# The first norm with its raw rows turned ahead of its factors, and the last output weights of layer 0 in halves of columns

## The diff under test

Three things are changed. In the first norm PE turns the rows of x as they come, after five large products that write nothing of use; ACT multiplies the turned rows with the gains into a buffer (first_turned, the space of xn); two small products with the identity spread the 256 factors over all partitions; DVE multiplies the buffer with them, one k at a time, and the first group of products of the projection waits for each k by itself. In the last block of layer 0, each expert's output weights come as two loads of 512 columns, first the four left halves and then the four right ones; the left half's product and combine stand ahead of the right half's product, and the residual sums are made half by half. In the last block of layer 1, the combine of the block before moves from between the chunks to both sides of the turn of the hidden values.

```diff
@@ -58,7 +58,7 @@
 
 
 
-TURNED_AT, ACT_AT, DVE_AT = {0: 0, 1: 4, 3: 8}, {0: 0, 1: 4, 3: 12}, {0: 0, 1: 4, 3: 6}
+TURNED_AT, ACT_AT, DVE_AT = {1: 5, 3: 9}, {1: 8, 3: 16}, {1: 8, 3: 10}
 NORM_PARTS = (1, 2, 1, 2, 2)
 NORM_AT = [sum(NORM_PARTS[:n]) + 1 for n in range(5)]
 COMB_END = [2 * (NBLK[0] - 1) + 4, 2 * (NBLK[0] - 1) + 4 + 2 * (NBLK[1] - 1) + 4]
@@ -241,6 +241,7 @@
         BETA, G, SP_, E1, T1, DCOL, DTOT, KF, TF, SSO, RSO = range(11)
 
 
+        first_turned = xn[:, :, :].rearrange("p t (k q) -> p (t k) q", q=T)
         s5w = yT[0:NS5, :, :].rearrange("p k t -> p (k t)").rearrange("p (n s) -> p n s", s=P)
         LRE, LIM, THE, TK, TR, TH, MAG, COS, SIN, DEN, NRE, CRE, CIM, TMP, VEC = range(15)
         s5dt = yT[0:NS5, 7, 250:252]
@@ -523,6 +524,10 @@
                 slot = V_AT[l, e][0]
                 sp.dma_start(ring_v[:, slot, :, :], w_expert_out[l][e].rearrange("(k p) n -> p k n", k=2)).then_inc(v_in[slot], 16)
 
+            def load_half_v(e, h):
+                slot, cols = V_AT[0, e][0], slice(h * 512, (h + 1) * 512)
+                sp.dma_start(ring_v[:, slot, :, cols], w_expert_out[0][e].rearrange("(k p) n -> p k n", k=2)[:, :, cols]).then_inc(raw_in if h else v_in[slot], 16)
             def load_block_v(b):
                 for q, e in enumerate(BLOCKS[1][b]):
                     sp.wait_ge(v_in[q], V_AT[1, e][1] - 16)
@@ -565,8 +570,12 @@
                             load_chunk(0, follows[n])
                         if (b, c) == (NBLK[0] - 1, 0) or (0 < b < NBLK[0] - 1 and c == 0):
                             sp.wait_ge(y_ps, out_done_at(0, b - 1))
-                            for e in BLOCKS[0][b]:
+                            for e in BLOCKS[0][b] if b < NBLK[0] - 1 else ():
                                 load_expert_v(0, e)
+                            for h in range(2) if b == NBLK[0] - 1 else ():
+                                for e in BLOCKS[0][b]:
+                                    load_half_v(e, h)
                 else:
                     sp.wait_ge(y5_ps, NQ)
                     load_block_v(0)
@@ -857,18 +866,13 @@
                 for k in range(4):
                     a.activation(xT[:, k, t * P:(t + 1) * P], bank[2 * t][:, k * P:(k + 1) * P], ACT.Copy, scale=gains[:, n, k:k + 1]).then_inc(xT_act, 1)
 
-            def norm_b(n):
-                for b in range(2):
-                    act.wait_ge(xT_ps, TURNED_AT[n] + b + 1)
-                    for k in (2 * b, 2 * b + 1):
-                        dst, src = xT[:, k, :], bank[b][:, (k % 2) * T:(k % 2) * T + T]
-                        if n == 0:
-                            dst, src = in_time(dst), in_rows(src)
-                        a.activation(dst, src, ACT.Copy, scale=gains[:, n, k:k + 1]).then_inc(xT_act, 1)
             norm_a(0)
             act.wait_ge(gain_in, 16)
-            norm_b(0)
+            act.wait_ge(ssq_ok, NT)
+            for k in range(KD):
+                act.wait_ge(xT_ps, k // 2 + 1)
+                a.activation(first_turned[:, k, :], bank[k // 2][:, (k % 2) * T:(k % 2) * T + T], ACT.Copy, scale=gains[:, 0, k:k + 1]).then_inc(xT_act, 1)
             act.wait_ge(par_in, 16 * N_PAR)
             a.activation(s5dt, s5dt, ACT.Exp).then_inc(s5_dt, 1)
             act.preload_act_table_set("silu_and_others")
@@ -1113,18 +1117,17 @@
                 dve.wait_ge(rstd_ok, NORM_AT[n] + t)
                 v.tensor_scalar(xn[:, t, :], res[:, t, :], rstd[:, n, t:t + 1], None, ALU.mult).then_inc(xn_ok, 1)
 
-            def norm_b(n):
-                for b in range(2, 4):
-                    dve.wait_ge(xT_ps, TURNED_AT[n] + b + 1)
-                    for k in (2 * b, 2 * b + 1):
-                        dst, src = xT[:, k, :], bank[b][:, (k % 2) * T:(k % 2) * T + T]
-                        if n == 0:
-                            dst, src = in_time(dst), in_rows(src)
-                        v.tensor_scalar(dst, src, gains[:, n, k:k + 1], None, ALU.mult).then_inc(xT_dve, 1)
-            norm_a(0)
-            dve.wait_ge(gain_in, 16)
-            norm_b(0)
+            mean_square(0)
+            dve.wait_ge(xT_ps, 5)
+            factors = gate[:, 0, 0:T]
+            for t in range(NT):
+                v.tensor_copy(factors[:, t * P:(t + 1) * P], bank[4][:, t * P:(t + 1) * P]).then_inc(xn_ok, 1)
+            dve.wait_ge(xn_ok, 2)
+            for k in range(KD):
+                dve.wait_ge(xT_act, k + 1)
+                v.tensor_tensor(in_time(xT[:, k, :]), in_rows(first_turned[:, k, :]), in_rows(factors), ALU.mult).then_inc(xT_dve, 1)
             dve.wait_ge(par_in, 16 * N_PAR)
             dve.wait_ge(cw_ps, 1)
             v.tensor_copy(convw[:, :], bank[7][:, 0:TAPS * 12]).then_inc(cw_ok, 1)
@@ -1802,15 +1805,16 @@
                             dve.wait_ge(more_step[l], n * STEPS + PART1)
                             v.tensor_tensor(pick[:, 0, :], pick[:, 0, :], pick_part[:, :], ALU.add).then_inc(more_step[l], 1)
                     dve.wait_ge(more_step[l], MORE * STEPS)
-                for t in range(NT):
-                    for h in range(2):
-                        dve.wait_ge(comb_ps, COMB_END[l] - 3 + 2 * t + h)
-                        r_ = res[:, t, h * 512:(h + 1) * 512]
-                        ins = v.tensor_tensor(r_, r_, bank[4 + 2 * t + h][:, :], ALU.add)
-                        if h == 0:
-                            c.mark(ins)
-                        else:
-                            ins.then_inc(res_ok, 1)
+                for i in range(4):
+                    h, t = (i % 2, i // 2) if l else (i // 2, i % 2)
+                    dve.wait_ge(comb_ps, COMB_END[l] - 3 + i)
+                    r_ = res[:, t, h * 512:(h + 1) * 512]
+                    ins = v.tensor_tensor(r_, r_, bank[4 + 2 * t + h][:, :], ALU.add)
+                    if h == 0:
+                        c.mark(ins)
+                    else:
+                        ins.then_inc(res_ok, 1)
 
             tile_rows(1, 0)
             router_groups(1, 1)
@@ -1860,14 +1864,18 @@
                     ins.then_inc(log_ps, 1)
 
             def first_norm():
-                pe.wait_ge(xn_ok, 2)
+                run_on(7, 5, ident[:, :].unsqueeze(1).to_broadcast((P, 4, P)))
+                pe.wait_ge(x_in, 16 * NT * LC)
                 for b in range(4):
                     for k in (2 * b, 2 * b + 1):
                         for t in range(NT):
-                            ins = nc.tensor.transpose(bank[b][:, (k % 2) * T + t * P:(k % 2) * T + (t + 1) * P], xn[:, t, k:D:KD], ident[:, :])
+                            ins = nc.tensor.transpose(bank[b][:, (k % 2) * T + t * P:(k % 2) * T + (t + 1) * P], res[:, t, k:D:KD], ident[:, :])
                     ins.then_inc(xT_ps, 1)
-                pe.wait_ge(xT_act, 4)
-                pe.wait_ge(xT_dve, 4)
+                run_on(7, 1, ident[:, :].unsqueeze(1).to_broadcast((P, 4, P)))
+                pe.wait_ge(rstd_ok, 1)
+                for t in range(NT):
+                    ins = mm(bank[4][:, t * P:(t + 1) * P], rstd[:, 0, t:t + 1].to_broadcast((P, P)), ident[:, :], start=True, stop=True)
+                ins.then_inc(xT_ps, 1)
 
             def w_here(key):
                 slot, n = W_AT[key]
@@ -2052,6 +2060,8 @@
                         for cc in range(2):
                             col = (2 * h + cc) * P
                             for k in range(KD):
+                                if (i, h, cc) == (0, 0, 0):
+                                    pe.wait_ge(xT_dve, k + 1)
                                 ins = mm(ps[:, cc * T:(cc + 1) * T], w[:, k, col:col + P], xT[:, k, :], start=(k == 0), stop=(k == KD - 1))
                     ins.then_inc(proj_ps, 1)
                     if (name, h) == ("sb_v", 0):
@@ -2251,7 +2261,8 @@
                                 pe.wait_ge(xs_dve, DVE_ALL)
                                 for m in range(2):
                                     read_weights(m)
-                        for t in (0, 1) if b == 1 and c == 3 else (c - 1,) if b > 1 and c in (1, 2) else ():
+                        late = l == 1 and b == NBLK[1] - 1
+                        for t in (0, 1) if b == 1 and c == 3 else (c - 1,) if b > 1 and c in (1, 2) and not late else ():
                             pe.wait_ge(ya_ok, 2 * n)
                             pe.wait_ge(pick_ok, n)
                             if (l, b, t) == (0, 1, 1):
@@ -2261,15 +2272,23 @@
                             table(b, 0)
                     extra = [spare_v(b, spare_q)] if SPARE[l] else []
                     outs = [in_block_v(b, q) if l else v_of(V_AT[l, e][0]) for q, e in enumerate(ours)]
+                    if late:
+                        pe.wait_ge(ya_ok, 2 * n)
+                        pe.wait_ge(pick_ok, n)
+                        combine(1 - par, False, False, [0]).then_inc(comb_ps, 1)
                     pe.wait_ge(hg_ok, n + 1)
                     turn_hidden().then_inc(t_ps, 1)
+                    if late:
```

(31 more changed lines are left out.)

## The computation

```python
def rmsnorm(x, g):
    xf = x.astype(jnp.float32)
    y = xf * lax.rsqrt(jnp.mean(xf * xf, axis=-1, keepdims=True) + RMS_EPS)
    return (y * g.astype(jnp.float32)).astype(x.dtype)

def even_mixer(h, w_in, conv_w, a_log, dt_bias, out_norm, w_out):
    proj = h @ w_in
    ...
    return y @ w_out

def hier_moe(h, w_rg, w_re, w_e_in, w_e_out):
    ...
    for e in range(N_EXPERTS):
        a, v = jnp.split(xt @ w_e_in[e], 2, axis=-1)
        y = y + gate[:, e:e + 1] * ((jax.nn.silu(a) * v) @ w_e_out[e]).astype(f32)
    return y.reshape(b, l, d).astype(h.dtype)

def reference(x, ...):
    h = x
    for layer in range(DEPTH):
        ...
        h = h + mixer(rmsnorm(h, ...))
        h = h + hier_moe(rmsnorm(h, ffn_norm[layer]), ...)
    return rmsnorm(h, final_norm)
```

## Where the time went without the edit

| what | before |
|---|---|
| median of 3 runs | 861.39 us (858.52 to 861.85) |
| the profiled execution's own time | 859.85 us |
| its span | 858.1 us |
| PE busy | 710.4 us (83%) |
| DVE, ACT, POOL busy | 314.1, 143.4, 173.5 us |
| DMA | 234.52 MB, mean 273 GB/s |
| loads of the input weights, issue to landing | 7.9 us the shortest, 9.7 us the median |
| issue of the first input weights | 4.96 us |
| issue of the output weights of the last block of layer 0 | 462.18 to 464.89 us, four loads |
| hidden's last chunk of that block begins | 470.95 us |

### Its profile

How to read it: one execution, slowest core, us unless ns; L and a number is a source line. 1 busy time by engine, 2 the same in 40 slices (tenths; PEclk the granted TensorE clock), 3 DMA queues, 4 the chain that set the end, 5 groups by cost and what they waited for, 6 DMA issues and landing times. The chain is left out here.

```text
span 858.1 us, 11318 instructions
## 1 busy us (share of the span) xinstructions
PE 710.4 (83%) x4417; PEld 375.3 (44%) x4417; DVE 314.1 (37%) x785; ACT 143.4 (17%) x295; POOL 173.5 (20%) x326
## 2 busy tenths in 40 slices
PE   3999988989998986788779566999899986766794
PEld 2888657866453521343433144545353221221221
DVE  2246164532245328254262289123733110111113
ACT  2112214422232110000000121103111010000001
POOL 5110015200054099800005437100000000000000
PEclk9999998999999996798899896999999998998889
DMA  7935220000789999999999941466398999999981
GB/s 250 308 106 188 99 99 2 1 1 1 293 338 293 410 377 369 411 395 399 410 407 408 395 150 43 171 271 245 126 409 304 411 408 409 409 410 408 408 339 51
DMA packets 82634, 234.52 MB, mean 273 GB/s; under 512 B 19216, under 2 KB 19344, under 8 KB 82448
## 3 DMA queue, kind: packets, MB, share of 16 engines
q1 hardware_dynamic: 82480, 233.47, 71.2%
q10 hardware_dynamic: 96, 0.26, 0.1%
HBM read 232.67 MB, written 1.05 MB: 272 GB/s over the span
## 5 line engine op out<-in xcount | busy, mean ns | idle before, releaser
L2155 PE MATMUL bank<-ring_w,xe 128*32 128x512 f32 (+1 forms) x1200 | 149.6, 624 | 28.2 <-DMA ring_w<-in_w_expert_in 27.9
L2196 PE MATMUL bank<-ring_v,act_gT 128*32 128x512 f32 (+1 forms) x416 | 60.6, 735 | 38.8 <-DMA ring_v<-in_w_expert_out 35.1
L2155 PEld LDWEIGHTS bank<-ring_w,xe 128*32 128x32 f32 x1200 | 36.8, 112 | 120.6 <-issue 119.9
L2204 PE MATMUL bank<-yrow,iota_slot 128*128 128x512 f32 x152 | 76.8, 632 | 4.0 <-issue 2.9
L638 POOL TENSOR_TENSOR rstd<-msq,neghalf 128x1 f32<-128x1 f32 (+1 forms) x8 | 5.7, 716 | 354.2 <-DVE msq L1110 333.1
L2055 PE MATMUL bank<-xT,ring_w 128*128 128x256 f32 x320 | 73.1, 392 | 1.9 <-issue 1.5
L1766 DVE TENSOR_TENSOR act_g<-act_a,bank 128x256 f32<-128x256 f32 x19 | 8.0, 420 | 173.7 <-ACT act_a L1008 173.7
L2055 PEld LDWEIGHTS bank<-xT,ring_w 128*128 128x128 f32 x320 | 62.9, 198 | 11.4 <-issue 1.9
L2371 PE MATMUL bank<-ring_w,xn 128*128 128x512 f32 x128 | 56.9, 600 | 0.0
L2204 PEld LDWEIGHTS bank<-yrow,iota_slot 128*128 128x128 f32 x152 | 27.2, 197 | 58.1 <-issue 57.8
L2196 PEld LDWEIGHTS bank<-ring_v,act_gT 128*32 128x32 f32 x416 | 15.5, 131 | 74.5 <-issue 73.1
(11 more groups left out here) (439 smaller groups left out, 1003.3 us busy)
## 6 DMA issues: line engine op xcount, KB each, us to landing
ring_w<-in_w_expert_in SPq DMA_DIRECT2D x32, 2048.0 KB, 15.9
ring_w<-in_w_expert_in SPq DMA_DIRECT2D x40, 1536.0 KB, 19.7
ring_v<-in_w_expert_out SPq DMA_DIRECT2D x47, 1024.0 KB, 14.7
ring_w<-in_w_expert_out SPq DMA_DIRECT2D x17, 1024.0 KB, 17.0
ring_w<-in_w_in_even SPq DMA_DIRECT2D x7, 2048.0 KB, 9.4
ring_w<-in_w_glu SPq DMA_DIRECT2D x4, 2048.0 KB, 16.2
ring_w<-in_w_out_even SPq DMA_DIRECT2D x2, 2048.0 KB, 7.8
ring_w<-in_w_expert_in SPq DMA_DIRECT2D x4, 1024.0 KB, 18.8
```

The costliest lines, as they stand in the source:

```text
L2155: ins = mm(bank[0][q * rows:(q + 1) * rows, :], xe[:, k, q * rows:(q + 1) * rows], w(k), start=(k == 0), stop=(k == KD - 1))
L2196: ins = mm(bank[2 + h][q * rows:(q + 1) * rows, :], act_gT[:, k, q * rows:(q + 1) * rows], w(k, h), start=(k == 0), stop=(k == 1))
L2204: ins = mm(bank[4 + 2 * t + h][:, :], pick[:, par, t * P:(t + 1) * P], yrow[:, h * 512:(h + 1) * 512], start=start, stop=stop)
```

## Timing with the edit

New time over old: 0.9873, so faster.

The kernel after the change takes 850.72 us (median of 6 runs, 847.7 to 853.42), beside 859.89 us before in 6 runs; the ratio is 0.9873, with a 95% interval from 0.9848 to 0.9898, which is 10.9 us less (8.8 to 13.1). The profiled execution took 853.18 us, its span is 851.5 us; it is one of the longer ones of its kernel, so the two traces differ by only 6.6 us.

The account below looks back on a forecast made before the run. The prediction took all three places to be on the path, with the blocks behind the first bound by PE. 6 + 4.2 + 1.4 = 11.6 us, from 861.4 to 849.8 us; it predicted 850.3 us, between 846.5 and 855.5.

Parts of the forecast that it names:

- The projection starts at 12.9 us and its first block, on a warm PE, ends near 27 (6 us less): First norm and projection: PE starts at 12.9 us, first block takes about 14 us, ending near 27 instead of 33.5.
- Nearly all of it reaches the end, as the mixer and the loads follow the projection: Behind the projection: blocks are bound by PE and expert loads wait for mixer steps, so nearly all 6 us reach the end.
- The way to the other side: Mixer's chain does not follow the projection's start, shorter-row loads push back the GLU's weights: 864 us; slower by over 0.5%: 0.02.
- The left half's product, the branch's gap and the left combine fall into the wait for the right halves (4.2 us less): End of layer 0: left halves land some 5 us earlier, their work is hidden; 4.5 us less, minus 0.3.
- The moved combine fills waits of 0.95 and 0.57 us (1.4 us less): Last block of layer 1: moved combines fill the waits of 0.95 and 0.57 us around the turn, 1.4 us less.
- the second term: End of layer 0, output weights in halves: 4.2 us less.
- the third: Last block of layer 1, combines moved around the turn: 1.4 us less.

## Looking back

### Why the prediction came out where it did

The main cause of the measured 10.9 us (8.8 to 13.1) is the first norm. With its change alone the kernel took 852.84 instead of 861.07 us, 7.2 us less (4.6 to 9.8). In the traces before and after the projection begins at 13.07 instead of 17.87 us and its first block takes 14.64 instead of 15.63 us, so that it ends 5.8 us earlier.

**The projection starts at 12.9 us and its first block, on a warm PE, ends near 27 (6 us less): right in its first and larger part.** It began at 13.07 us, held by the first weights as the prediction had it, and the block ended at 27.71 us. Of the 6 us the prediction had 5.0 from the earlier start, and 4.8 came. The rest, 1.6 us from an already warm PE, is not shown to be the change's: PE turned x in 1.93 and 1.95 us where large products kept it busy until x was there, and in 3.50 us where they were left out, but the first block with the old norm took 15.63 and 15.46 us in two traces and 14.05 us in three. Without the large products the block ended at 29.6 instead of 27.5 us and the kernel gained 4.5 (2.7 to 6.3) instead of 7.2 us (4.6 to 9.8), one pair of traces and two intervals that overlap. The trace of before has one of the long blocks; against the mean end of the five old traces, 32.6 us, the block ends 4.9 us earlier and not 5.8. In the trace without the products such a long block begins largely at half clock: the granted clock was 0.59 in its first 4.2 us and 1.00 behind. The Trainium skill, page "TensorE: Matmul & The Clock Gate", section "What's actually happening", says that a gate passes half of the clock until PE has been active. These two stretches agree.

**Nearly all of it reaches the end, as the mixer and the loads follow the projection: right.** The load of the output projection's weights, which waits for a step of the projection, was issued at 70.00 instead of 75.80 us, the same 5.8 us. Over the five traces with the old first norm and the three with the new one, the first block's end moved by 4.4 us and the last hidden chunk of layer 0 by 4.6 us on average. Single traces differ by up to 3.7 us over that stretch of equal code (435.0 to 438.7 us), so one pair of them says little. The way to the other side did not come either: the loads in halves were not slow enough to push back what follows, for the first weights of the GLU were issued 1.98 us behind the last hidden chunk's begin before and after (472.93 and 468.36 us).

**The left half's product, the branch's gap and the left combine fall into the wait for the right halves (4.2 us less): wrong, this is the step that failed.** From the last hidden chunk to the last residual sum it took 22.17 instead of 22.92 us, 0.75 us less. The left halves were there 4.8 us earlier than the whole weights, near the forecast 5, but the work on them took PE 10.2 us (product 3.64, gap 2.88, combine 3.75 us), and the right halves were there at most 6.2 us behind the left ones, by 478.0 us; PE came to them at 482.0. The prediction never added this work up. By its own rows half the product (2.8), the gap (2.63) and half the combine (1.8) make 7.3 us, already more than the 5 us of wait that were to hide them. The larger part of the delay is the branch. With the halves alone, and with extra products that keep PE busy ahead of the left one, the combine came 6.6 us behind the product's begin, though that product took 2.41 and 1.92 us instead of 3.64. When the branch was put behind the block's last combine, the combine came 3.4 us behind the product's begin, PE came to the right halves after 7.05 instead of 10.3 us, and the stretch fell from 21.7 to 18.3 us, which is about what the prediction had expected of the halves. The gap, 4.4 us, then stood ahead of the S5 layer and its first product began at 501.5 us although its operand was ready near 497, so in the trace the time was given back. PE's clock came second: the left combine took 3.75 us at half clock (granted 0.50) where the later one took 1.98 at full clock. The extra products left the stretch at 21.9 us, since PE then waits 4.7 us at the branch, and the combine was at half clock in all four kernels with halves, so its 1.8 us were never tried by themselves. Timed alone, the halves gave 3.5 us (2.0 to 5.0), of which the traces locate some 0.9; the rest stays open.

**The moved combine fills waits of 0.95 and 0.57 us (1.4 us less): right in its mechanism, too small.** The two waits add up to 1.52 us, and both are gone. The stretch from the hidden to the output products went from 13.10 to 10.83 us, 2.27 us less: the other 0.75 us lies in PE's own work, which passes through three chunks in a row in 6.98 instead of 7.31 us, through the two parts of the combine in 3.63 instead of 3.83, and through the turn in 0.22 instead of 0.44. Alone the moved combine made the kernel 3.1 us faster (2.0 to 4.2).

The sum was 11.6 us, the terms located between the traces of before and after are 5.8 + 0.75 + 2.3 = 8.9 us (8.0 if each old stretch is taken as a mean of its traces), and the measured gain is 10.9 (8.8 to 13.1). That 850.3 us came so near to 850.72 is partly luck: the second term was 3.5 us too large, the third 0.9 too small, and 2 to 3 us of the timing are not located.

### What to carry to other kernels

When transfers are split so that work can start on the first part, follow the engine's own chain from the first landing on, with its clock at that place and with every branch in between, and add it up; if the chain is longer than the wait for the rest, the split gives little (here 0.9 us of stretch instead of 4.2). A scale by row can be applied behind a turn or product, so the turn needn't wait for it, which here let the projection begin 4.8 us earlier. Before a difference of 1 to 2 us between two traces is put down to an edit, compare the same stretch in other traces of equal code. Where an engine waits around a short step of a chain, independent work of earlier blocks belongs on both sides of it.

### What the runs showed of the hardware

A conditional branch on PE left PE idle for 4.19 and 4.68 us behind short left products (2.41 and 1.92 us, with an eviction of 0.6 us in the idle time), and for 4.38 us where it had been moved. It was 2.6 to 2.9 us behind products of 3.64 to 5.64 us, and nothing visible behind one of 6.56 us. At the end of layer 1, where DMA moves little (4 GB/s from 835 to 846 us in the trace of before), the same branch showed 0.24 to 0.57 us in four traces and nothing in the other four. The profile names no releaser for these gaps, only "issue".

The DMA records of the same traces say more. In each of the eight, one packet of a queue marked "instruction" (q8, 38 packets in all of the trace of before) begins 2.6 to 2.8 us before the first PE instruction behind the branch at the end of layer 0: at 486.75 us with the combine at 489.47 before, at 478.80 with the combine at 481.56 in the run of the halves with extra products that keep PE busy ahead of the left one. Where the branch was moved, the packet moved too, to 491.03 us, with the next product at 493.65. Where no gap shows, the packet began at 477.80 us, under the product of 6.56 us, and the combine followed at 480.63. The view of the queues from 478.70 to 481.50 us in the run with the extra products shows its packet (number, MB, share of 16 engines):

```profile
q8 instruction: 1, 0.02, 2.5%
```

The Trainium skill, page "Runtime: NRT & Kernel Launch", section "Instruction fetch mechanics", says that a taken branch to code outside the pages already fetched waits for a fetch by DMA. The packets agree with that in all eight traces. No run changes the fetch by itself, and what sets the moment at which the packet begins, 3.7 to 5.6 us behind the product's begin, stays open.

The granted clock of the first 20 us isn't to be trusted: sixteen turns took 3.50 us in one run and 1.93 us in another, with 1.00 granted in both stretches, and from 17.8 to 22.0 us PE began 12 products in the trace of before and 19 in that of the kernel with the halves alone, again with 1.00 granted in both.

```profile
7.50:11.10 3.60, 3.53 (x18) 3.56 (x19) 0.17 (x1) 3.51 (x8) 1.17 (x3) 1.00 1.04 399
```

This is the busy time by stretch of the run without the large products, in the stretch of its slow turning. Durations of equal instructions decide there.
